# The stride of a chunked transpose moved from the normalising write to the transpose's read

### Which function is being tuned?

```python
def rms_norm(x, w):
    xf = x.astype(jnp.float32)
    inv = lax.rsqrt(jnp.mean(xf * xf, axis=-1, keepdims=True) + EPS)
    return (xf * inv).astype(x.dtype) * w

h = rms_norm(x, attn_norm_w[i])
... h @ w_in
```

### Which lines change?

The norm and the convolution's normalisation write their result in its own order. `Turn` and the gather of the experts' tokens read every eighth column instead, and the feed-forward's transposes every fourth. To match, five square weights, the feed-forward's second weight and one vector of gains are loaded in the order "(p k)", or "(j p c)" for that second weight. The RWKV projection alone keeps adjacent chunks.

```diff
-        def load_square(sp, n, w, quarters=range(8), order="(k p) n -> p k n"):
+        def load_square(sp, n, w, quarters=range(8), order="(p k) n -> p k n"):
...
-            def __init__(self, src, gain, hi, lo):
-                self.src = src
+            def __init__(self, src, gain, hi, lo, order="p t (f k) -> p t f k"):
+                self.src = src.rearrange(order, k=KC)
...
-                            tr = nc.tensor.transpose(bank[4 + b][:, at:at + P], self.src[:, t, (2 * b + kk) * P:(2 * b + kk + 1) * P],
+                            tr = nc.tensor.transpose(bank[4 + b][:, at:at + P], self.src[:, t, :, 2 * b + kk],
                                                      ident)
...
-        def in_rows(v):
-
-            return v.rearrange("p (f k) -> p f k", k=KC)
-
-        def by_chunk(v):
-
-            return v.rearrange("p (k f) -> p f k", k=KC)
-
...
-                        ins = nc.vector.tensor_scalar(by_chunk(self.xn[:, t, :]), in_rows(self.src[:, t, :]),
-                                                      self.stat[:, t:t + 1], None, ALU.mult)
+                        ins = nc.vector.tensor_scalar(self.xn[:, t, :], self.src[:, t, :], self.stat[:, t:t + 1], None,
+                                                      ALU.mult)
...
-                if name == "ssd_norm_w":
-                    with nc.allow_non_contiguous_dma(reason="one gain per partition and chunk"):
-                        act.dma_start(cols[:, 1 + j, :], A[name][0].rearrange("(k p) -> p k", k=KC)).then_inc(vec_loaded, 16)
-                else:
-                    act.dma_start(cols[:, 1 + j, :], A[name][0].rearrange("(p k) -> p k", k=KC)).then_inc(vec_loaded, 16)
+                act.dma_start(cols[:, 1 + j, :], A[name][0].rearrange("(p k) -> p k", k=KC)).then_inc(vec_loaded, 16)
...
-                                              xn[:, t, (4 * b + kk) * P:(4 * b + kk + 1) * P],
+                                              xn.rearrange("p t (f k) -> p t f k", k=KC)[:, t, :, 4 * b + kk],
...
-            load_square(sp, Q_RWKV, A["w_rwkv_proj_2"][0], range(4))
+            load_square(sp, Q_RWKV, A["w_rwkv_proj_2"][0], range(4), "(k p) n -> p k n")
...
-        c_dev_sq = carve(6384, NT, D)
-        turn_c = Turn(c_dev_sq, None, None, None)
+        turn_c = Turn(ctok, None, None, None)
...
-                nc.vector.tensor_scalar(by_chunk(c_dev_sq[:, t, :]), in_rows(ctok[:, t, :]), st2[:, 8 + t:9 + t], st2[:, 10 + t:11 + t],
+                nc.vector.tensor_scalar(ctok[:, t, :], ctok[:, t, :], st2[:, 8 + t:9 + t], st2[:, 10 + t:11 + t],
                                         ALU.add, ALU.mult).then_inc(c_normed.sem, 1)
...
-        turn_h = Turn(heads, None, t0h, t0l)
+        turn_h = Turn(heads, None, t0h, t0l, "p t (k f) -> p t f k")
...
                             tr = nc.tensor.transpose(bank[2 + b][:, at:at + P],
-                                                     sq[t][:, (2 * b + cc) * P:(2 * b + cc + 1) * P], ident)
+                                                     sq[t].rearrange("p (f c) -> p f c", c=4)[:, :, 2 * b + cc], ident)
...
-            v2 = A["w_ff2_2"][0].rearrange("(j c p) n -> p j c n", j=FF_J, c=4)
+            v2 = A["w_ff2_2"][0].rearrange("(j p c) n -> p j c n", j=FF_J, c=4)
```

More of the change, by code:

```diff
@@ L1656, in sp_ple @@
                 load(sp, Q_PLE + k, [(raw[:, (Q_PLE + k) % RING, :], v[:, k, :])])
-            load_square(sp, Q_GATE, A["w_ple_gate"][0], order="(p k) n -> p k n")
+            load_square(sp, Q_GATE, A["w_ple_gate"][0])
         def pe_ple(pe):
@@ L1790, in sp_in2 @@
                     load(sp, n, [(pair_view(raw, n, TW), v[:, 2 * q:2 * q + 2, c * TW:(c + 1) * TW])])
-            load_square(sp, Q_CONV, A["w_conv_proj_2"][0], order="(p k) n -> p k n")
-            load_square(sp, Q_RWKV, A["w_rwkv_proj_2"][0], range(4))
+            load_square(sp, Q_CONV, A["w_conv_proj_2"][0])
+            load_square(sp, Q_RWKV, A["w_rwkv_proj_2"][0], range(4), "(k p) n -> p k n")
             for j, (dst, name) in enumerate(((ka_row, "k_a_2"), (lng, "ln_x_g_2"), (lnb, "ln_x_b_2"))):
@@ L1796, in sp_in2 @@
             sp.wait_ge(*heads_gated.at(3))
-            load_square(sp, Q_RWKV, A["w_rwkv_proj_2"][0], range(4, 8))
+            load_square(sp, Q_RWKV, A["w_rwkv_proj_2"][0], range(4, 8), "(k p) n -> p k n")
             load_square(sp, Q_OUT2, A["w_out_2"][0])
@@ L2089, in act_conv @@
             act.dma_start(rk_row, row(A["r_k_2"][0].rearrange("h d -> (h d)"), D)).then_inc(rk_loaded, 16)
+        c_dev_sq = carve(6384, NT, D)
         def dve_conv(dve, order):
```

### Where does the old version spend its time?

One profiled execution on the slowest core, in us unless ns is written; L12 is line 12 of the kernel. 1 busy time (PEld: TensorE's weight loads), 2 busy tenths in 40 slices (PEclk: granted clock), 3 DMA queues, 4 the chain that ended last, 5 costly groups with the idle time before them and its releaser, 6 DMA issues.

```text
span 1673.8 us, 20936 instructions
## 1 busy us (share of the span) xinstructions
PE 1413.8 (84%) x6952; PEld 1157.4 (69%) x6952; DVE 885.4 (53%) x1440; ACT 725.6 (43%) x1212; POOL 608.0 (36%) x326
## 2 busy tenths in 40 slices
PE   5989987976999999987799835526999999799997
PEld 4878876756776777665677634425899997578885
DVE  1464254336887888764239964556656655321012
ACT  4455464333766666646433312225232232344343
POOL 5867667310000000015675415223100003657884
PEclk9989996797999999999899966777999999999998
DMA  6646440142998989863753323222100002436662
GB/s 203 178 128 169 145 143 25 51 149 69 329 309 285 308 303 303 294 211 101 204 164 113 112 68 107 93 73 66 37 1 0 0 0 101 151 107 182 177 191 84
DMA packets 127091, 239.92 MB, mean 143 GB/s; under 512 B 16133, under 2 KB 32183, under 8 KB 126893
## 3 DMA queue, kind: packets, MB, share of 16 engines
q1 hardware_dynamic: 116672, 228.17, 43.2%
q10 hardware_dynamic: 10349, 10.84, 2.2%
HBM read 234.79 MB, written 1.05 MB: 141 GB/s over the span
## 4 chain that ended last, share of the span: by engine, by line
PE 67%; DVE 14%; DMA 10%; ACT 5%; issue 2%; ACTq 2%; SPq 1%; DVEq 0%
PE bank L284 12%; PE bank L285 12%; PE bank L286 12%; DMA work<-proj 6%; PE bank L2236 3%; DVE wlo L278 3%; PE bank L2254 3%; PE bank L2250 2%; DMA raw<-in_w_exp_up 2%; PE bank L2220 2%; PE bank L2752 2%; PE bank L2753 2%; PE bank L2754 2%; DVE work L751 2%; PE bank L356 1%
## 5 line engine op out<-in xcount | busy, mean ns | idle before, releaser
L278 POOL TENSOR_TENSOR wlo<-raw,whi 128x1024 fp32r<-128x1024 f32 (+1 forms) x234 | 565.3, 2434 | 828.5 <-ACT whi L273 828.0
L284 PE MATMUL bank<-whi,t0h 128*128 128x512 f32 (+1 forms) x1072 | 443.1, 413 | 83.5 <-POOL wlo L278 64.6
L273 ACT ACTIVATE whi<-raw 128x1024 fp32r<-128x1024 f32 (+1 forms) x366 | 376.8, 1053 | 290.5 <-PE bank L286 220.5
L285 PE MATMUL bank<-wlo,t0h 128*128 128x512 f32 (+1 forms) x1072 | 430.3, 401 | 0.0
L286 PE MATMUL bank<-whi,t0l 128*128 128x512 f32 (+1 forms) x1072 | 429.4, 401 | 0.0
L284 PEld LDWEIGHTS bank<-whi,t0h 128*128 128x128 f32 x1072 | 208.0, 194 | 143.2 <-issue 80.8
L286 PEld LDWEIGHTS bank<-whi,t0l 128*128 128x128 f32 x1072 | 207.1, 193 | 49.0
L285 PEld LDWEIGHTS bank<-wlo,t0h 128*128 128x128 f32 x1072 | 207.4, 194 | 45.2 <-issue 1.7
L278 DVE TENSOR_TENSOR wlo<-raw,whi 128x1024 fp32r<-128x1024 f32 x132 | 156.9, 1221 | 26.5 <-ACT whi L273 25.2
L2019 DVE SCALAR_TENSOR_TENSOR work<-work,proj 128x256 f32<-128x256 f32 x210 | 113.0, 596 | 2.0
L356 PE MATMUL bank<-const,work 128*128 128x128 f32 x128 | 28.5, 414 | 64.4 <-DVE work L444 53.2
(11 more groups left out here) (415 smaller groups left out, 2022.4 us busy)
## 6 DMA issues: line engine op xcount, KB each, us to landing
raw<-in_w_ff SPq DMA_DIRECT2D x64, 512.0 KB, 3.6
raw<-in_w_exp_down SPq DMA_DIRECT2D x124, 256.0 KB, 4.6
raw<-in_w_in SPq DMA_DIRECT2D x60, 496.0 KB, 3.7
raw<-in_w_in SPq DMA_DIRECT2D x56, 512.0 KB, 3.7
raw<-in_w_exp_gate SPq DMA_DIRECT2D x66, 256.0 KB, 4.9
raw<-in_w_exp_up SPq DMA_DIRECT2D x66, 256.0 KB, 6.0
proj<-in_w_exp_gate SPq DMA_DIRECT2D x62, 256.0 KB, 4.3
proj<-in_w_exp_up SPq DMA_DIRECT2D x62, 256.0 KB, 5.6
```

What stands on the lines that cost most here:

```text
L273: nc.scalar.activation(whi[:, s, 0:width], raw_of(n)[:, 0:width], ACT.Copy).then_inc(hi_ready, 1)
L278: ins = (nc.vector if split_by_vector(n) else nc.gpsimd).tensor_tensor(wlo[:, s, 0:width], raw_of(n)[:, 0:width], whi[:, s, 0:width].bitca ...
L284: nc.tensor.matmul(dst, hi, wh, start=first, stop=False)
L285: nc.tensor.matmul(dst, hi, wl, start=False, stop=False)
```

### How fast was the old version?

| what | value |
|---|---|
| median of three runs | 1667.78 us (1665.7 to 1675.63) |
| the profiled execution, time and span | 1675.63 us, 1673.8 us |
| TensorE matmul busy | 1413.8 us, 84% |
| TensorE weight load busy | 1157.4 us, 69% |
| VectorE busy | 885.4 us, 53% |
| ScalarE busy | 725.6 us, 43% |
| GpSimd busy | 608.0 us, 36% |
| chain that ended last | TensorE 67%, VectorE 14%, DMA 10%, ScalarE 5% |

### Faster or slower?

The edit cost 0.75% of the run time.

| kernel | median | lowest to highest | runs | ratio, 95% interval |
|---|---|---|---|---|
| before | 1668.51 us | 1665.7 to 1675.63 | 5 | |
| after | 1681.47 us | 1677.83 to 1687.45 | 5 | 1.0075, 1.0053 to 1.0095 |

The change made the kernel slower by 13 us, 0.75%, well clear of the uncertainty.

A forecast was written before the change was run, and what follows sets the result against it. Bound by one serial chain: VectorE normalises, TensorE turns, ScalarE and VectorE split, then the next products start. Minus 5 us for VectorE's writes plus 13 us for TensorE's strided reads gave 1676 us, between 1659 and 1702.

The forecast's parts named there:

- VectorE's gain: Normalising writes, twelve times on the path: 1372 ns falls to an estimated 0.95 us, 0.4 us saved each, about 5 us.
- TensorE's loss: 384 weight loads in turns, feed-forward and gathers become strided: 4 us at 10 ns each, 22 us at 58 ns; taken 13 us.
- between the 10 and 58 ns: Extra cost per strided load on TensorE: 10 ns if the load stays hidden, 58 ns if it shows.
- Nothing added for the experts' stage or the weights' layout: Weights' new layout keeps the same runs per descriptor, and no wait for the gains' small transfer shows: nothing added.
- The rival: Strided loads hidden behind matmuls, one slow write shrinking, VectorE's contiguous form at twice estimated speed: 1658 us; no separate chance given.
- The slow write: In the normalising writes on VectorE, one write of 3.4 us was to shrink too, as part of the 1658 us case.

### Why was the prediction right in direction and low in size?

**The outcome.** The main cause of the 13 us is the gather of the experts' tokens: with its read alone put back to adjacent columns the changed kernel took 1664.5 us instead of 1681.5 us, and with that read alone made strided the kernel before took 1687.7 us instead of 1667.4 us. The forecast was 1676 us, within 1659 to 1702 us; the time, 1681.47 us, lies inside, on the forecast side, and the loss was 13 us instead of 8. That it came so close is partly luck: the gathers were priced 11.6 us too low and the other strided reads at least 6.0 us too high, and the two errors cancel in part.

**VectorE's gain, set at 5 us.** The mechanism was right, and the size of one write was not. The write in order was extrapolated to 0.95 us for 1024 elements, from shorter operations; its median was 0.75 us, against 1.37 us with the regrouping. The trace shows 8.3 us less in twelve writes, 3.1 of them in the first pair. Not all of that reached the end: the third pair was 1.07 us shorter, yet from its start to that of the fourth took 40.87 us before (757.19 to 798.06) and 40.66 us after (757.98 to 798.64). The kernel with no strided read at all took 1662.0 us, 5.4 us below the kernel before (ratio 0.9968, 0.9949 to 0.9988, or 2.0 to 8.5 us), so in time the forecast 5 us fit. The shorter write fits the Trainium skill (VectorE: DVE Perf Modes, Mode 2×_2P), by which an operation with a single float32 tensor in SBUF can run at two elements per cycle. The trace agrees in so far as the subtraction of two tensors of the same size still took 1221 ns.

The median also hid four slow writes. Before, four of the ten regrouped writes took 2.9 to 3.4 us; after, three of ten took 2.3 to 2.8 us. All seven began while a subtraction of GpSimd was running, and none of the other thirteen did. The first pair gained so much because its second write (749 instead of 3321 ns) now began 0.1 us ahead of such a subtraction instead of 0.4 us behind its start; the prediction had not counted on that. No run moved GpSimd's work by itself.

**TensorE's loss, set at 13 us.** Here lies the step that failed: the term was mis-sized, in both directions. The prediction gave all 384 strided loads one price, 13 us / 384 = 34 ns, between the 10 and 58 ns that it read from the experts' transposes at every second column. That row stood for the wrong case twice over: it was a transpose, and its step, 8 bytes, lies below the step at which an ordinary matmul's load grew dear (196 ns at 8 bytes, 330 ns at 16).

- The 160 loads of the gathers were so given 5.4 us. They cost 17.0 us in the trace (21.7 to 38.7 us), because an ordinary matmul's load at every eighth column went from 192 to 336 ns and the matmuls then came 235 ns apart instead of 111 ns ((7.69 - 0.40) / 31 and (3.73 - 0.28) / 31).
- The 224 transposes (160 in the turns, 64 in the feed-forward) were given 7.6 us. By an estimate from the traces they cost at most about 1.6 us: their loads lengthened too, from 140 to 209 ns in the feed-forward, but stayed behind the matmuls, which grew by 10 ns.

Written as ordinary matmuls, the same transposes of the feed-forward at the same step had loads of 329 ns, which shows that the kind of operation made the difference. What lets a transpose hide its load was not taken further.

**Nothing added for the experts' stage or the weights' layout.** With the gathers alone put back in the changed kernel, the experts' stage shortened by 14.8 us when its four gathers shortened by 15.8 us, so it had taken almost nothing back. In the kernel before, making them strided lengthened the stage by 9.6 us only in the traces, where the one profiled execution of before was 8 us above its median, while the medians moved by 20.3 us; how much the stage takes back there stays open. The new layouts cost nothing that can be seen, since the kernel that keeps them and drops the strided reads is faster than the kernel before, and the weights' queue carried 116672 packets in both profiles. The small transfer of gains was not run by itself. Of the square weights four change their order, not five, as the description of the change says.

**The rival.** The strongest way to the other side had the strided loads hidden behind the matmuls, one slow write of 3.4 us shrinking, and VectorE at twice the estimated speed, for 1658 us. The hidden loads were right for the transposes and wrong for the gathers; with the gathers out of the way the kernel did reach 1662 to 1665 us. The slow write was misread: the row's longest time stood for four such writes, of which one shrank to 0.75 us and three by 0.5 to 0.6 us. VectorE's write in order took 0.75 us, not half of 0.95 us.

### What carries over to other kernels?

Before a stride is moved to TensorE, look at what reads it: here a strided float32 read cost a transpose at most about 7 ns by estimate (1.6 us / 224), and an ordinary matmul's load at every eighth column 144 ns in the record and 124 ns in spacing, on the path. Price such a read from a row of the same kind of operation at the same step, not from the nearest row that is also strided. And when one tile has several readers, a layout that is good for most of them can be undone by one: here the gathers' 80 calls in five places cost more than twelve faster writes gave.

### What did the runs show of the hardware that was not expected?

- The price of a strided ordinary float32 weight load is a step: 192, 196, 330 and 336 ns at 4, 8, 16 and 32 bytes between elements.
- A transpose's load differs already at 8 bytes: 140 ns at 4 bytes, 198 ns at 8, 209 ns at 16, and 195 ns at 32 (the 16 transposes of one turn at the higher clock). The cacheline note of the Trainium skill (SBUF — State Buffer) fits the ordinary loads but not this rise between 4 and 8 bytes; here the measurement decides. It showed little in the spacing, 108 ns without a stride and 118 ns at 16 bytes ((1.03 - 0.272) / 7 and (1.11 - 0.283) / 7).
- A normalising write that began while GpSimd was subtracting took 2.3 to 3.4 us, and any other 1.4 us at most. The first pair took 4.50 us regrouped and 1.42 us in order; GpSimd's subtractions beside it began at 12.54 us before and 12.65 us after, where the pair's second write began at 12.95 and 12.55 us. GpSimd's lines beside the first pair, before and after (start us, us):

```profile
12.54 5.73 POOL L278 TENSOR_TENSOR wlo<-raw,whi 128x992 fp32r<-128x992 f32 x2 [12.09 <-ACT whi L273]
```

```profile
12.65 5.05 POOL L278 TENSOR_TENSOR wlo<-raw,whi 128x992 fp32r<-128x992 f32 x2 [12.20 <-ACT whi L273]
```

The same holds for all 70 writes in the seven traces: 23 began during such a subtraction, and these alone were slow. No run varied GpSimd's work to test it.
